# RWKV mixer: the second pair's keys computed from unrounded tokens and weights

## The chip, the cores and the metric

The kernel runs as one program on one core of a Trainium2 chip. The metric is the device time of one execution in microseconds (us); shorter is better. A core has TensorE (PE in the profile; its weight loads are PEld), VectorE (DVE), ScalarE (ACT), GpSimd (POOL) and SyncE (SP), which issues most DMAs. Each engine works through its own list in order, and the lists wait for one another through semaphores.

## The reference, cut to what matters

The program is a two-layer backbone over 256 context tokens and 256 latent tokens of width 1024. Layer 0 is a Hyena mixer and a dense SwiGLU; layer 1 is a bidirectional RWKV-7 mixer and a mixture of experts. The change is in the RWKV mixer, where the keys are one of the projections:

```python
up = jnp.pad(u, ((0, 0), (1, 1), (0, 0)))
xx = 0.5 * (up[:, :-2] + up[:, 2:]) - u
xr, xw, xk, xv, xa, xg = [u + xx * mu[j] for j in range(6)]
r = heads(xr @ w_rkv[0])
k = heads(xk @ w_rkv[1])
v = heads(xv @ w_rkv[2])
kk = l2_normalize(k * k_k.astype(F32).reshape(H, N))
...
kd = k * (1.0 + (a - 1.0) * k_a.astype(F32).reshape(H, N))
dirs.append((jnp.exp(-jnp.exp(logw)), kd, -kk, kk * a))
```

Then, for both directions and every head of width 64, a scan carries a 64 by 64 state over all tokens: `S <- S diag(w) + (S a) b^T + v k^T`, `y = S r`.

## The kernel before, in words

**Pairs.** The 16 heads are worked through as eight pairs of two heads (128 channels each); in the code `pair(i, more)` on every engine, `i` from 0 to 7, written out one after another. The keys of a pair are a product of its 1024 by 128 weights (`wst[:, 1]`, eight tiles of 128 rows) with the mixed tokens `XK` (eight tiles of 128 by 512). While pair i is worked on, the projections of pair i+1 are put between its steps; the functions for that begin with `ahead_`. A pair begins with the scores between its keys and queries (lines 1422 and 1443), goes on with the keys of the next pair (`ahead_keys`), then the inversion by levels (lines 1363 and 1374), and ends with the chain of states: seven steps of a small product on PE (line 1581) and an update on DVE (line 3010), with a tile of the next pair's values (line 1327) on PE in each step and one of `ahead_k`, `ahead_b`, `ahead_a` (lines 2872, 2876, 2880) on DVE.

**Two ways to multiply.** The first pair's keys are float32 products of `wst` and `XK` (`first_keys`, line 1272). Those of the other seven pairs use operands rounded to float32r, in two digits each: the rounded value ("high") and what it leaves of the unrounded one ("low"). Each tile takes three products: high by high, high by low, low by high (lines 1287 to 1289). ACT makes the high digit of the weights (`next_high`, line 2080), DVE their low digit (`next_low`, line 2885), once for each pair, in the pair before; for the second pair, before pair 0 begins. POOL makes the tokens' digits once: the high ones in `keys_high_digits` (line 2384), the low ones in `keys_low_digits` (line 2389). The low digits are written over `XK` itself, so `XK` is gone from then on.

**What sets the order.** Each engine's list is written out by hand. `step(engine, semaphore, name, item)` waits until the named step of that pair is done, and `one(...)` counts a step where it is issued; the table `_pair_steps` fixes the order of the names on each semaphore, and every name occurs once in each pair (where a pair has no instruction for a name, a neighbour adds two to the semaphore). PE's `ahead_keys(1)` waits for `next_low` and, tile by tile, for POOL's low digits (`digits_high`). DVE's `ahead_r` (line 2892) makes the queries that the second kind of scores (line 1443) waits for. POOL's `pair` copies gates and unit blocks (lines 2401, 2406, 2393) and, in `ahead`, makes two products (line 2379) for the next pair after DVE's `key_unit` (line 2868). SP loads a pair's weights in pieces through one queue: the keys' tiles as soon as the keys before are done (line 837), and the rest after the `gate` step.

Of the kernel before, what the change touches and what calls it, by code (L numbers as in the profile page):

```python
# [33 lines left out]
KT = D // P  # L34
# [28 lines left out]
LD_KEYS, LD_LORA, LD_VALUES, LD_QUERIES, LD_PAIR = 32, 64, 96, 128, 160  # L63
# [201 lines left out]
def one(steps, name):  # L265


    names = STEPS[steps]
    assert names[PLACE[steps] % len(names)] == name, (steps, name, names[PLACE[steps] % len(names)])
    PLACE[steps] += 1  # L270
    return 1
# [74 lines left out]
def build(nc, a, out, consts):  # L346
    ctx = ExitStack()
    with ctx, nc.allow_non_contiguous_dma(reason="a few short columns"):
        sems = {}

        def sem(name):
            if name not in sems:
                sems[name] = ctx.enter_context(nc.semaphore(name))
            return sems[name]

        arena = ctx.enter_context(nc.sbuf_tensor("arena", [P, ARENA], F32))
        bank = [ctx.enter_context(nc.psum_tensor(f"bank{i}", [P, 512], F32)) for i in range(8)]
# [144 lines left out]
        XK, XV, XR = sb(KT, T), sb(KT, T), sb(KT, SEQ)  # L502
# [13 lines left out]
        wst = sb(3, KT, P)  # L516
# [28 lines left out]
        last = mark()  # L545
# [135 lines left out]
        def settle(eng):  # L681

            eng.sem_inc(sem("settled"), 1)
# [18 lines left out]
        def step(eng, steps, name, item):  # L702

            eng.wait_ge(sem(steps), (item + 1) * len(STEPS[steps]) + STEPS[steps].index(name) + 1)
# [209 lines left out]
        def _(pe):  # L914
# [106 lines left out]
            for j, n in enumerate(ROW_FILL):  # L1021
                last = pe.transpose(bank[5][:, j * P:j * P + n], rows[0:n, j, :], ident[0:n, 0:n])
# [45 lines left out]
            for m in range(24):  # L1068
# [6 lines left out]
                for k in range(KT):  # L1075
# [5 lines left out]
                    last = pe.matmul(bank[m % 4][:, :], wl[:, k, :], uh, start=False, stop=(k == KT - 1))  # L1081
# [76 lines left out]
            for m in range(KT):  # L1158
# [8 lines left out]
                for k in range(KT):  # L1167
# [5 lines left out]
                    last = pe.matmul(bank[m % 4][:, :], wl[:, k, :], zh, start=False, stop=(k == KT - 1))  # L1173
# [33 lines left out]
            for c in range(FT // 2):  # L1207
# [3 lines left out]
                for g in range(2):  # L1211
                    for m in (4, 5, 6, 7, 0, 1, 2, 3) if c + g == 0 else range(KT):
# [8 lines left out]
                        last = pe.matmul(bank[m][:, :], wl[:, o, :], hh, start=False, stop=final)  # L1221
# [8 lines left out]
            for k in (6, 7):  # L1230
                pe.wait_ge(sem("residual_done"), 8 + k + 1)
                last = pe.matmul(b, meanm, XT[:, k, :], start=False, stop=(k == 7))
# [8 lines left out]
            for k in range(KT):  # L1241
                pe.wait_ge(sem("xm_ready"), k + 1)
                last = pe.matmul(bank[0][:, :], lw1[:, k, :], XM[:, k, :], start=(k == 0), stop=(k == KT - 1))
            last.then_inc(sem("lora_full"), 1)
            for k in range(KT):
                pe.wait_ge(sem("xm_ready"), KT + k + 1)
                last = pe.matmul(bank[1][:, :], la1[:, k, :], XV[:, k, :], start=(k == 0), stop=(k == KT - 1))
# [14 lines left out]
            mm = pe.matmul  # L1262
# [13 lines left out]
            def fill(n):  # L1276

                for _ in range(n):
                    settle(pe)

            def ahead_keys(j):
                step(pe, "ahead_vectors", "next_low", j - 1)
                settle(pe)
                for k in range(KT):
                    if j == 1:
                        pe.wait_ge(sem("digits_high"), KT + k + 1)
                    mm(bank[7][:, :], keys_w_high[:, k, :], keys_high[k], start=(k == 0), stop=False)
                    mm(bank[7][:, :], keys_w_high[:, k, :], keys_low[k], start=False, stop=False)
                    last = mm(bank[7][:, :], keys_w_low[:, k, :], keys_high[k], start=False, stop=(k == KT - 1))
                last.then_inc(sem("ahead_products"), one("ahead_products", "keys"))  # L1290
# [123 lines left out]
            def pair(i, more):  # L1414
# [23 lines left out]
                for d in range(2):  # L1438
                    for kind in range(2):
                        for c in range(4):  # L1440
                            x = (2 * d + kind) * 2 + c // 2
                            for h in range(2):
                                last = mm(bank[4 + h][hd(c % 2), x * C:x * C + C],
                                          (Bt, Kt)[kind][d][hd(h), SEQ + c * C:SEQ + c * C + C],
                                          Rt[d][hd(h), c * C:c * C + C], start=True, stop=True)
# [11 lines left out]
                            if x == 2 * NB - 1:  # L1457
                                last.then_inc(sem("pair_products"), one("pair_products", f"z_{h}"))

                if more:  # L1460
                    ahead_keys(i + 1)
                for h in range(2):
                    step(pe, "pair_copies", f"score_copy_{h}", i)
# [9 lines left out]
                for x in range(2 * NB):  # L1473
                    d, b = divmod(x, NB)
                    for h in range(2):
                        last = pe.transpose(bank[2 + h][:, x * C:x * C + C], At[d][hd(h), b * P:b * P + P], ident[hd(h), hd(h)])
# [15 lines left out]
                for t in range(SEQ // P):  # L1492
                    cs = slice(t * P, t * P + P)
                    last = mm(bank[5][:, cs], heads1, KD[:, cs], start=True, stop=True)
# [6 lines left out]
                for d in range(2):  # L1501
                    for b in range(NB):
                        for h in range(2):
                            for r in range(2):
                                last = mm(bank[2 * d + h][hd(r ^ h), b * P:b * P + P], TT[h][hd(r), d * NB + b, :],
                                          Q[hd(r), 2 * h + d, b, :], start=True, stop=True)
# [13 lines left out]
                for x in range(2 * NB):  # L1520
                    d, b = divmod(x, NB)
                    for h in range(2):
                        for s_ in range(2):
                            last = mm(bank[4 + s_][hd(h), x * C:x * C + C], Q[hd(s_), 2 * h + d, b, 0:C],
                                      Btok[d][hd(s_), b, hd(h)], start=True, stop=True)
# [4 lines left out]
                for x in range(2 * NB):  # L1530
                    d, b = divmod(x, NB)
                    if more and x == NB:
                        ahead_values(i + 1, range(1, 2))
                    for part in range(2):
                        for h in range(2):
                            for s_ in range(2):
# [3 lines left out]
                                last = mm(bank[6 + s_][hd(h), x * C:x * C + C], left, right, start=(part == 0),  # L1540
                                          stop=(part == 1), skip_group_check=True)
# [4 lines left out]
                for d in range(2):  # L1546
                    for c in range(4):
                        for h in range(2):
                            b, r = 2 + c // 2, hd(c % 2)
                            x = 2 * d + c // 2  # L1550
                            last = mm(bank[c % 2][hd(h), x * C:x * C + C], Q[r, 2 * h + d, b, 0:C],
                                      ARR[h][r, 4 * d + c // 2, :], start=True, stop=True)
                for d in range(2):
                    for part in range(2):
                        for c in range(4):
                            for h in range(2):
# [3 lines left out]
                                last = mm(bank[c % 2][hd(h), SEQ + c // 2 * C:SEQ + c // 2 * C + C], left, right,  # L1560
                                          start=(d == 0 and part == 0 and c < 2), stop=False, skip_group_check=True)
# [8 lines left out]
                for st in range(1, 8):  # L1570
# [4 lines left out]
                    for d in range(2):  # L1575
# [3 lines left out]
                        if st < 7:  # L1579
                            for h in range(2):  # L1580
                                last = mm(bank[4 + d][hd(h), 0:C], MO[hd(h), 8 * d + c, :], ST[d][hd(h), st, :],
                                          start=True, stop=True)
                            last.then_inc(sem("pair_products"), one("pair_products", f"moved_{st}_{d}"))
                        if st >= 4:
                            for h in range(2):
                                last = mm(bank[c % 2][hd(h), SEQ + (c - 4) // 2 * C:SEQ + (c - 4) // 2 * C + C],
                                          ST[d][hd(h), st, :], GT[hd(h), 4 * d + c - 4, :],
                                          start=False, stop=(st == 7 and d == 1), skip_group_check=True)
# [7 lines left out]
                for t in range(SEQ // P):  # L1596
                    cs = slice(t * P, t * P + P)
                    last = mm(bank[4][:, cs], heads64, YF[:, cs], start=True, stop=True)
# [6 lines left out]
                for t in range(SEQ // P):  # L1605
                    cs = slice(t * P, t * P + P)
                    last = mm(bank[5][:, cs], heads64, YS[:, cs], start=True, stop=True)
# [39 lines left out]
            for n in range(4, KT):  # L1647
                last = mean3(n)
            last.then_inc(sem("ln_mean"), 1)
            for k in range(KT):  # L1650
                pe.wait_ge(sem("ln_square"), 16 + k + 1)
                last = pe.matmul(bank[ln_banks(3)[1]][:, 0:SEQ], meanm, SQ[:, k, 0:SEQ], start=(k == 0), stop=(k == KT - 1))
# [3 lines left out]
            for half in range(2):  # L1656
                last = pe.matmul(bank[half][:, :], ones, diag[:, 4 * half:4 * half + 4, :], start=True, stop=True)
# [142 lines left out]
        def _(act):  # L1800
# [276 lines left out]
            def next_high(j):  # L2077
                act.wait_ge(sem("ld_pair"), (j + 1) * LD_PAIR + LD_KEYS)
                step(act, "ahead_products", "keys", j)
                act.copy(keys_w_high, wst[:, 1]).then_inc(sem("ahead_copies"), one("ahead_copies", "next_high"))  # L2080
# [42 lines left out]
            def ahead_values(j):  # L2123
                step(act, "ahead_products", "values", j)
                done = one("ahead_copies", "value_copy")
                if j == KT - 1:
                    done += one("ahead_copies", "next_high")
                act.copy(Vf, bank[2][:, :]).then_inc(sem("ahead_copies"), done)

# [90 lines left out]
            ahead_key_log(0)  # L2220
            ahead_exps(0)
            ahead_values(0)
            next_high(0)
            ahead_queries(0)
            ahead_gate(0)
            for i in range(KT - 1):
# [107 lines left out]
        def _(pool):  # L2334
# [51 lines left out]
            def keys_low_digits():  # L2386
                for k in range(KT):
                    pool.wait_ge(sem("digits_high"), k + 1)
                    pool.tensor_tensor(keys_low[k], XK[:, k, :], keys_high[k].bitcast(F32), ALU.subtract)\
                        .then_inc(sem("digits_high"), 1)  # L2390

            def unit_blocks(h):
                pool.tensor_copy(TM[h], eye32.unsqueeze(1).to_broadcast([P, 2 * NB, HC]))\
                    .then_inc(sem("pair_pool"), one("pair_pool", f"eye_{h}"))
# [28 lines left out]
            pool.wait_ge(sem("lora_full"), 3)  # L2423
            for h in range(2):
                unit_blocks(h)
            keys_low_digits()
            for i in range(KT - 1):
                pair(i, True)
            pair(KT - 1, False)
            pool.wait_ge(sem("ld_tail"), 80)  # L2430
# [55 lines left out]
        def _(dve):  # L2486
# [396 lines left out]
            def next_low(j):  # L2883
                step(dve, "ahead_copies", "next_high", j)
                dve.tensor_tensor(keys_w_low, wst[:, 1], keys_w_high.bitcast(F32), ALU.subtract)\
                    .then_inc(sem("ahead_vectors"), one("ahead_vectors", "next_low"))

            def ahead_r(j):
                step(dve, "ahead_copies", "query_copy", j)
                for d in range(2):  # L2890
                    done = one("ahead_vectors", "next_low") if d == 0 and j == KT - 1 else 0
                    dve.tensor_tensor(Rt[d], Rf, EP[d][:, seg[1]], ALU.mult)\
                        .then_inc(sem("ahead_vectors"), done + one("ahead_vectors", f"r_{d}"))

# [139 lines left out]
            for d in range(2):  # L3034
                ahead_k(0, d)
                ahead_b(0, d)
                ahead_a(0, d)
            next_low(0)
            ahead_r(0)
            for i in range(KT - 1):  # L3040
                pair(i, True)
# [207 lines left out]
```

## Time and profile before

| | us |
|---|---|
| median of 3 runs | 2353.7 (2351.63 to 2355.56) |
| the profiled execution | 2355.08 |
| its span, first to last instruction | 2353.2 |
| PE busy in the span | 2275.5 (97%) |
| DVE, ACT, POOL busy | 1569.6, 1267.3, 201.4 |

The span runs from the first to the last instruction of the profiled execution; all stretches below are counted in us from its start. The RWKV pairs lie between about 850 and 1300 us. An overlapping matmul's end is modelled, so spacing between starts says more than a single duration. Float32 products are recorded as two matmuls each.

### The profile page before, as it was taken

The page shows a single profiled execution, that of the slowest core. Times are in us where ns is not written, and L with a number is a line of the kernel's source. Part 1 is how long each engine was busy: PE and PEld are TensorE (multiplying, and loading weights), DVE is VectorE, ACT ScalarE, POOL GpSimd, SP SyncE. Part 2 cuts the span into 40 slices and gives each one's busy share as a digit, 9 for nine tenths or more (in the row PEclk, how much of TensorE's full clock was granted, in tenths as well). Part 3 has the DMA queues.
Part 4 walks back from the last instruction along what each step waited for, and adds up shares of the span by engine and source line. Part 5 has one row for each costly group of instructions (what it writes and reads, how often), then busy time and mean ns, then how long its engine had stood idle before and what let it go on. Part 6 is the DMA issues. An engine that isn't in the chain of part 4 may idle for free.

```text
span 2353.2 us, 57929 instructions
## 1 busy us (share of the span) xinstructions
PE 2275.5 (97%) x25142; PEld 1872.2 (80%) x25142; DVE 1569.6 (67%) x1784; ACT 1267.3 (54%) x1399; POOL 201.4 (9%) x200
## 2 busy tenths in 40 slices
PE   8999999999999899999998899999999999999998
PEld 4677666888888478888887688888888888888886
DVE  2544685322233676666665288888888888888888
ACT  4422024322232555555554277878787778787774
POOL 2000561100000040000001020000000000000010
PEclk9999999999999999999999999999999999999999
DMA  8556216233232521211102489999999999999994
GB/s 279 196 215 232 91 45 207 72 107 89 90 105 92 166 68 56 62 59 59 56 25 70 182 326 366 375 370 371 386 357 377 364 382 361 378 368 380 360 391 170
DMA packets 228493, 512.00 MB, mean 218 GB/s; under 512 B 15271, under 2 KB 108223, under 8 KB 228031
## 3 DMA queue, kind: packets, MB, share of 16 engines
q1 hardware_dynamic: 225470, 498.61, 58.5%
q10 hardware_dynamic: 1730, 7.10, 0.9%
q0 software_dynamic: 1152, 4.19, 0.6%
q8 instruction: 114, 1.87, 0.3%
q14 instruction: 27, 0.22, 0.0%
HBM read 492.58 MB, written 17.30 MB: 217 GB/s over the span
## 4 chain that ended last, share of the span: by engine, by line
PE 89%; DVE 4%; ACT 3%; DMA 2%; issue 1%; POOL 0%; ACTq 0%; SPq 0%; DVEq 0%
PE bank L1719 27%; PE bank L1749 13%; PE bank L1202 4%; PE bank L1203 3%; PE bank L1204 3%; PE bank L1108 2%; PE bank L1079 2%; PE bank L1080 2%; PE bank L1081 2%; PE bank L1327 2%; PE bank L1363 2%; PE bank L1220 2%; PE bank L1219 2%; PE bank L1221 2%; PE bank L1374 2%
## 5 line engine op out<-in xcount | busy, mean ns | idle before, releaser
L3121 DVE TENSOR_TENSOR w_low<-expert_w,w_high 128x1792 fp32r<-128x1792 f32 (+2 forms) x384 | 771.8, 2024 | 120.8 <-ACT w_high L2283 118.1
L2283 ACT CAST w_high<-expert_w 128x1792 fp32r<-128x1792 f32 (+2 forms) x384 | 652.0, 1701 | 217.0 <-PE bank L1719 144.5
L1719 PE MATMUL bank<-w_high,xg_high 128*128 128x448 f32 x1024 | 294.2, 368 | 4.0 <-DVE xg_low L3111 4.0
L1719 PE MATMUL bank<-w_high,xg_low 128*128 128x448 f32 x1024 | 293.1, 367 | 0.0
L1719 PE MATMUL bank<-w_low,xg_high 128*128 128x448 f32 x1024 | 293.1, 367 | 0.0
L1719 PEld LDWEIGHTS bank<-w_high,xg_high 128*128 128x128 f32 x1024 | 191.6, 189 | 21.3 <-DVE xg_low L3111 4.1
L1719 PEld LDWEIGHTS bank<-w_high,xg_low 128*128 128x128 f32 x1024 | 192.8, 188 | 16.9
L1719 PEld LDWEIGHTS bank<-w_low,xg_high 128*128 128x128 f32 x1024 | 192.9, 188 | 15.8
L1749 PE MATMUL bank<-w_high,hid_high 128*128 128x512 f32 x448 | 175.8, 392 | 0.0
L1749 PE MATMUL bank<-w_high,hid_low 128*128 128x512 f32 x448 | 174.9, 390 | 0.0
L1749 PE MATMUL bank<-w_low,hid_high 128*128 128x512 f32 x448 | 174.7, 390 | 0.0
L1202 PE MATMUL bank<-u_high,ring_high 128*128 128x512 f32 x352 | 139.3, 396 | 1.9 <-DVE u_low L2764 1.9
L1203 PE MATMUL bank<-u_low,ring_high 128*128 128x512 f32 x352 | 139.0, 395 | 0.0
L1204 PE MATMUL bank<-u_high,ring_low 128*128 128x512 f32 x352 | 138.4, 393 | 0.0
L2783 DVE TENSOR_TENSOR arena<-arena,bank 128x512 f32 (+1 forms) x22 | 15.1, 687 | 127.5 <-ACT arena L2019 127.5
L2019 ACT ACTIVATE arena<-bank 128x512 f32<-128x512 f32 x22 | 13.2, 599 | 158.8 <-PE bank L1204 158.8
L1749 PEld LDWEIGHTS bank<-w_high,hid_low 128*128 128x128 f32 x448 | 84.1, 188 | 17.8
L1749 PEld LDWEIGHTS bank<-w_low,hid_high 128*128 128x128 f32 x448 | 84.2, 188 | 16.9
L1749 PEld LDWEIGHTS bank<-w_high,hid_high 128*128 128x128 f32 x448 | 84.2, 188 | 16.7
L2480 POOL DMA_INDIRECT arena<-slot_rows,arena x4 | 8.3, 2086 | 871.9 <-POOLq L2475 864.4
L1935 ACT ACTIVATE arena<-bank,arena 128x512 f32<-128x512 f32 x24 | 16.5, 688 | 120.2 <-PE bank L1081 120.2
L1202 PEld LDWEIGHTS bank<-u_high,ring_high 128*128 128x128 f32 x352 | 66.5, 189 | 17.9 <-issue 2.7
(442 smaller groups left out, 4063.8 us busy)
## 6 DMA issues: line engine op xcount, KB each, us to landing
expert_w<-in_moe_w_dram SPq DMA_DIRECT2D x128, 1792.0 KB, 9.7
expert_w<-in_moe_w_dram SPq DMA_DIRECT2D x32, 2048.0 KB, 10.6
arena<-in_mod_w_dram SPq DMA_DIRECT2D x48, 1024.0 KB, 8.3
expert_w<-in_moe_w_dram SPq DMA_DIRECT2D x32, 1536.0 KB, 10.3
arena<-in_ffn_w_dram SPq DMA_DIRECT2D x44, 512.0 KB, 5.1
slot_rows<-arena SPq DMA_DIRECT2D x25, 512.0 KB, 5.5
arena<-in_hy_w_in_dram SPq DMA_DIRECT2D x12, 1024.0 KB, 5.3
arena<-in_rw_w_rkv_dram SPq DMA_DIRECT2D x48, 256.0 KB, 2.9
```

The costliest lines, as they stand in the source:

```text
L1079: pe.matmul(bank[m % 4][:, :], wh[:, k, :], uh, start=(k == 0), stop=False)
L1080: pe.matmul(bank[m % 4][:, :], wh[:, k, :], ul, start=False, stop=False)
L1081: last = pe.matmul(bank[m % 4][:, :], wl[:, k, :], uh, start=False, stop=(k == KT - 1))
L1108: last = pe.matmul(bank[2 * part + f][:, :], fwd[:, tt, (2 * part + f) * P:(2 * part + f + 1) * P], ZT[:, 2 * s + tt, half * 512:half * 51 ...
L1202: pe.matmul(bank[b + h][:, :], wh[:, c, :], uh, start=(k == 0), stop=False)
L1203: pe.matmul(bank[b + h][:, :], wh[:, c, :], ul, start=False, stop=False)
L1204: last = pe.matmul(bank[b + h][:, :], wl[:, c, :], uh, start=False, stop=(k == KT - 1))
L1219: pe.matmul(bank[m][:, :], wh[:, o, :], hh, start=first, stop=False)
L1719: last = pe.matmul(bank[b0 + v][:, 0:EH], x[:, k, :], w_[:, kk, v * EH:v * EH + EH], start=(k == 0 and x is XGH and w_ is wh), stop=(k == ...
L1749: last = pe.matmul(bank[4 + i_][:, :], x[:, f, :], w_[:, f - 4 * half, :], start=(c == 0 and f == 0 and x is HTH and w_ is wh), stop=(c == ...
L2283: act.copy(high_piece(kind, n), piece(kind, ering[q % ERN], n // 2, n % 2))\
L3121: dve.tensor_tensor(piece(kind, low[s], n // 2, n % 2), piece(kind, ering[s], n // 2, n % 2), high_piece(kind, n).bitcast(F32), ALU.subtract)\
```

## The change

The second pair's keys (made during pair 0) are now products of `wst` and `XK` as they are, two matmul records for each of the eight tiles, in the new PE function `second_keys`. The split of that pair's weights, `next_high(0)` on ACT and `next_low(0)` on DVE, is gone; neighbouring instructions add the missing counts. POOL makes the tokens' low digits after its list for pair 0, ahead of its list for pair 1; the high ones are made where they were. PE's wait for the low digits stands ahead of the third pair's keys.

```diff
+            def second_keys():
+                pe.wait_ge(sem("ld_pair"), LD_PAIR + LD_KEYS)
+                step(pe, "ahead_copies", "rate_sig_0", 0)
+                for k in range(KT):
+                    last = mm(bank[7][:, :], wst[:, 1, k, :], XK[:, k, :], start=(k == 0), stop=(k == KT - 1))
+                last.then_inc(sem("ahead_products"), one("ahead_products", "keys"))
+
             def ahead_keys(j):
                 step(pe, "ahead_vectors", "next_low", j - 1)
+                if j == 2:
+                    pe.wait_ge(sem("digits_high"), 2 * KT)
                 settle(pe)
                 for k in range(KT):
-                    if j == 1:
-                        pe.wait_ge(sem("digits_high"), KT + k + 1)
...
-                if more:
+                if i == 0:
+                    second_keys()
+                elif more:
                     ahead_keys(i + 1)
...
             def ahead_values(j):
                 step(act, "ahead_products", "values", j)
                 done = one("ahead_copies", "value_copy")
-                if j == KT - 1:
+                if j in (0, KT - 1):
                     done += one("ahead_copies", "next_high")
...
             ahead_values(0)
-            next_high(0)
             ahead_queries(0)
...
+            pair(0, True)
             keys_low_digits()
-            for i in range(KT - 1):
+            for i in range(1, KT - 1):
                 pair(i, True)
...
-                    done = one("ahead_vectors", "next_low") if d == 0 and j == KT - 1 else 0
+                    done = one("ahead_vectors", "next_low") if d == 0 and j in (0, KT - 1) else 0
...
-            next_low(0)
             ahead_r(0)
```

## Rows read from the trace of the kernel before

**Rows 1.** The page: the chain that ended last, by engine (share of the span).
```profile
PE 89%; DVE 4%; ACT 3%; DMA 2%; issue 1%; POOL 0%; ACTq 0%; SPq 0%; DVEq 0%
```
**Rows 2.** Timeline into pair 0: start, us, engine, line, operation [idle, releaser].
```profile
844.74 1.33 DVE L2872 TENSOR_TENSOR arena<-arena 128x512 f32<-128x512 f32 x1
846.05 1.04 ACT L2080 CAST keys_w_high<-arena 128x1024 fp32r<-128x1024 f32 x1
848.28 0.37 ACT L2132 COPY arena<-bank 128x256 f32<-128x256 f32 x1 [1.19 <-PE bank L1341]
848.79 12.56 POOL L2389 TENSOR_TENSOR keys_low<-arena,keys_high 128x512 fp32r<-128x512 f32 x8
849.29 1.75 DVE L2876 TENSOR_TENSOR arena<-arena 128x512 f32<-128x512 f32 x1
850.96 1.75 DVE L2880 SCALAR_TENSOR_TENSOR arena<-arena 128x512 f32<-128x512 f32 x1
852.63 2.29 DVE L2885 TENSOR_TENSOR keys_w_low<-arena,keys_w_high 128x1024 fp32r<-128x1024 f32 x1
852.86 3.69 PE L1422 MATMUL bank<-arena 64*64 64x64 f32 x128 [3.15 <-DVE arena L2880]
854.85 2.89 DVE L2892 TENSOR_TENSOR arena<-arena 128x256 f32<-128x256 f32 x2
857.85 1.98 PE L1443 MATMUL bank<-arena 64*64 64x64 f32 x64 [1.30 <-issue]
866.66 1.45 PE L1363 MATMUL bank<-arena 32*32 32x32 f32 x128
```
**Rows 3.** Busy time by stretch, columns as in the first row.
```profile
core 0: us, PE busy (x) PEld busy (x) DVE busy (x) ACT busy (x) POOL busy (x), PEclk, DMA share, GB/s
849.80:852.00 2.20, 0.00 (x0) 0.00 (x0) 2.20 (x2) 0.32 (x1) 2.20 (x2) 1.00 0.22 60
852.00:862.20 10.20, 8.05 (x198) 7.32 (x199) 9.89 (x13) 1.17 (x2) 10.20 (x10) 0.50 0.28 80
1292.30:1302.50 10.20, 5.21 (x290) 4.87 (x291) 3.13 (x7) 0.23 (x1) 1.03 (x1) 1.00 0.48 157
```
**Rows 4.** Timeline into pair 1: the same operations.
```profile
912.35 1.22 DVE L2885 TENSOR_TENSOR keys_w_low<-arena,keys_w_high 128x1024 fp32r<-128x1024 f32 x1
914.27 0.76 DVE L2892 TENSOR_TENSOR arena<-arena 128x256 f32<-128x256 f32 x2 [0.70 <-ACT arena L2132]
915.61 2.09 PE L1422 MATMUL bank<-arena 64*64 64x64 f32 x128
917.52 1.11 PE L1443 MATMUL bank<-arena 64*64 64x64 f32 x64
918.57 0.51 PE L1287 MATMUL bank<-keys_high,keys_w_high 128*128 128x512 f32 x1
924.37 1.45 PE L1363 MATMUL bank<-arena 32*32 32x32 f32 x128
```
**Rows 5.** Timeline, the first pair's keys.
```profile
819.92 7.11 PE L1272 MATMUL bank<-arena 128*128 128x512 f32 x16
```
**Rows 6.** Timeline, POOL and DVE in pair 0's chain of states.
```profile
899.35 2.94 POOL L2379 TENSOR_TENSOR arena<-arena 128x512 f32<-128x512 f32 x2 [14.53 <-DVE arena L2868]
901.48 1.36 DVE L2876 TENSOR_TENSOR arena<-arena 128x512 f32<-128x512 f32 x1
903.15 0.67 DVE L2880 SCALAR_TENSOR_TENSOR arena<-arena 128x512 f32<-128x512 f32 x1
905.15 0.52 DVE L3010 SCALAR_TENSOR_TENSOR arena<-bank,arena 128x64 f32<-128x64 f32 x2 [0.34 <-PE bank L1581]
905.58 0.68 DVE L2876 TENSOR_TENSOR arena<-arena 128x512 f32<-128x512 f32 x1
906.85 0.52 DVE L3010 SCALAR_TENSOR_TENSOR arena<-bank,arena 128x64 f32<-128x64 f32 x2 [0.58 <-PE bank L1581]
908.55 0.52 DVE L3010 SCALAR_TENSOR_TENSOR arena<-bank,arena 128x64 f32<-128x64 f32 x2 [0.58 <-PE bank L1581]
```
## The prediction

> **What bounds the kernel now.** I read the page's chain first: 89% of the chain that ended last is PE and only 4% DVE [rows 1]. So an edit pays if it takes time from PE, or takes away a wait in which PE stands still; time saved on ACT, DVE or POOL alone pays nothing. Then I read the timeline where the change works, the start of pair 0, and beside it the same operations at the start of pair 1, where nothing of the first pair's special work runs. Last come the stretches with the granted clock.
>
> Pair 0's scores start at 852.86, after 3.15 us in which PE is idle and waits for DVE's `ahead_a` (L2880); the inversion by levels starts at 866.66, 13.80 us later [rows 2]. In pair 1 the same work takes 924.37 - 915.61 = 8.76 us [rows 4]. The 5.04 us of difference have two parts. One is a second wait of 1.30 us ahead of L1443 (857.85), for DVE's L2892, which ends at 857.74 because L2885 (2.29 us) stands ahead of it [rows 2]. The other is the clock: from 852.0 to 862.2 the granted clock is 0.50, the 1.2 GHz level, after a stretch in which PE did nothing, and 1.00 (2.4 GHz) ahead of that [rows 3]. The scores take 3.69 us there against 2.09 us in pair 1 [rows 2, 4].
>
> Why is DVE late? While POOL makes the low digits (12.56 us from 848.79), the two-operand DVE operations on 128x512 in SBUF take 1.75 us (L2876, L2880) [rows 2] against 0.68 and 0.67 alone [rows 6]; the weights' low digit takes 2.29 against 1.22, and the pair of L2892 2.89 against 0.76 [rows 2, 4]. DVE and POOL slow each other.
>
> **The change part by part.** I sum against the profiled execution, 2355.08 us (2353.2 of span and 1.9 around it). It stands 1.4 above the median, 2353.7, so I take my difference off both.
>
> *POOL's low digits leave the start of pair 0.* L2876 and L2880 go from 1.75 each to 0.68 and 0.67: 2.15 us. They are what PE waits for, so the scores start at about 852.86 - 2.15 = 850.7. PE's idle gap shrinks from 3.15 to 1.0 us [rows 2, 6].
>
> *The split of pair 1's weights goes.* On ACT, `next_high` (1.04 us at 846.05) is followed by a wait of 1.19 us for PE ahead of L2132: ACT gains nothing that anybody waits for [rows 2]. On DVE, L2885 goes. L2892 then follows L2880 and ends at about 850.5 + 0.76 = 851.3, long before the scores do; the wait of 1.30 us ahead of L1443 is gone, and nothing takes its place [rows 2, 4].
>
> *The keys' product changes kind.* Before, from the first key product to the levels: 924.37 - 918.57 = 5.80 us at full clock, for 24 products [rows 4]. Unrounded, the first pair's keys show 16 matmul records over 7.11 us at full clock [rows 5]. So PE pays +1.3 us. PE's new waits cost nothing: ACT splits the second pair's weights at 846.05, so they have landed by then, and L2872 at 844.74 already works with what `rate_sig_0` gave [rows 2]. The Trainium skill would price this higher: "FP8 and Floating Point Precision", section "TensorE Precision Notes", has true float32 as four passes through the array. Four passes against three of the same length would add 5.80 / 3 = 1.9 us, an estimate; by the rows it is 1.3, and I go by the rows.
>
> *The clock.* With a gap of 1.0 us in place of 3.15 I expect the clock to stay up. For it: between 1292.3 and 1302.5 PE is busy only 5.21 of 10.2 us and the clock stays at 1.00 [rows 3]. Then the stretch from the scores to the levels is pair 1's 8.76 with the dearer keys, 8.76 + 1.3 = 10.06 us: the levels start at 850.7 + 10.1 = 860.8 in place of 866.66. The gain by there is **5.9 us**. The levels themselves ran at full clock already.
>
> *The low digits come back later.* In POOL's list they now stand behind pair 0's L2379 (899.35 to 902.29) and ahead of pair 1's copies [rows 6]. All times here are those of before; the whole moves by the gain. Eight subtractions, 12.56 us [rows 2], from 902.3 to 914.9: right over the chain of states. There DVE has, in each step, one operation of the `ahead` kind and two small L3010, and slack of 0.34, 0.58 and 0.58 us ahead of the last three steps [rows 6]. Four `ahead` operations lie wholly in the new overlap (903.15 to 908) and the rest of one in part: L2876 at 901.48 took 1.36 with POOL beside it for 0.8 us and would take 1.75, +0.39. The price of each of the four has two ends: 1.33 us as L2872 took at 844.74 beside L2379 [rows 2], so +0.65; or 1.75 as beside the low digits themselves, +1.07. I take 1.75, since it is the same POOL operation. L3010 reads one operand from PSUM and is 64 wide; it stays as it is (the pairs beginning at 905.15, 906.85 and 908.55 take 0.52 each [rows 6]), though if it doubled too it would cost some 0.5 us in each of four steps, 2 us more, the upper end. Sum: 0.39 + 4 x 1.07 - (0.34 + 0.58 + 0.58) = **+3.2 us**. Lower end: 4 x 0.65 - 1.5 = +1.1. PE's value tiles in these steps do not hide it: PE waits for each state in list order, and the slack taken off is all that they left.
>
> The Trainium skill's rule is against the change here: "GPSIMD Engine Reference", section "8. Key points", says that GpSimd shares its SBUF interfaces with VectorE, and contention meets DVE instructions with two SBUF inputs. The trace agrees (1.75 against 0.68 us). By the rule L3010, with one input in PSUM, is spared; without any contention the digits would cost nothing here.
>
> *Behind the chain of states.* DVE's `next_low(1)` (L2885, 912.35) and L2892 come as the digits end, so at 912.35 + 3.2 = 915.6 they find POOL idle [rows 4]. If they did not, L2892 would still have 917.52 - 915.03 = 2.5 us before L1443 needs it. Pair 2's keys wait for all sixteen digit counts, at 918.57 at the earliest; the last comes at 914.9. POOL's copies for pair 1 queue behind the digits, but their input (L2892, 915.03) is no earlier [rows 4]. SP: pair 2's key weights may load when pair 1's keys are done, some 6 us sooner than before; they are needed half a pair later. No DMA is added or moved in a list.
>
> Net: -5.9 + 3.2 = -2.7 us: 2355.1 -> 2352.4 for a profiled execution like this one, **2351.0 us** as a median.
>
> **The rivals.**
>
> *A. The clock falls all the same.* PE still stands idle for 1.0 us. Suppose it falls at 852.0 and returns at 862.2 as before. The scores then start at 850.7, are 1.3 / 2.09 = 62% done by 852.0, and the rest takes 0.38 x 3.69 = 1.4, L1443 1.98 [rows 2, 4]: the keys start at 855.4. Sixteen records at half clock are 0.86 us each (twice 0.43, from 7.11 / 16.5), so 7.9 are done by 862.2 and the other 8.1 take 3.5: the levels start at 866. The gain is 0.7 and the digits still cost 3.2: +2.5 us, **2356.2**, slower than before. It decides if the clock falls before some 857: each us at half clock costs half a us, and 5.4 us of it eat the 2.7. For it: it fell here once. Against: the gap that it followed was three times as long.
>
> *B. The later overlap is nearly free.* If DVE's operations take 1.33 beside POOL and slack hides more, the cost is 1.1 or less: -5.9 + 1.1 = -4.8, **2348.9**; with no cost at all 2347.8. For it: the row at 844.74. Against: two rows of 1.75 beside the very operation that moves.
>
> *C. The later overlap is dearer,* L3010 too: -5.9 + 5.2 = -0.7, **2353.0**. The change then only moves the wait from one end of pair 0 to the other. Against it: one input of L3010 is in PSUM.
>
> **How the numbers follow.** The forecast has 0.50, A 0.15, B 0.20, C 0.15. A measurement of this kernel can tell about 0.2% (4.7 us) from no change. The forecast, C and A lie within; of B about three quarters, and of the forecast's spread (an earlier clock change elsewhere moves a run by some us, as the runs' 3.9 us show) a sixth, lie beyond 4.7 us: faster 0.24. Slower by that much needs A and C together, or a wait that I don't see: 0.05. Same 0.71. The range runs from B without cost to the near side of A: 2347.7 to 2355.2.
>
> **What would show it right or wrong.** Right: the scores of pair 0 start 1.0 us behind PE's gate products; the clock stays 1.00 from 850 to 862; L2876 and L2880 there take 0.7 us; the key stretch takes 7.1 us; the scores of pair 0 to the levels take 10.1. In the chain of states the `ahead` operations take 1.75 beside line 2389's low digits, and from the levels of pair 0 to those of pair 1 are 57.7 + 3.2 us where there were 57.7. Wrong: a clock of 0.50 in pair 0 (A), `ahead` operations of 1.3 or less (B), L3010 over 0.5 us for one (C), or pair 1's L1443 waiting for L2892.

## The result, and the profile after

| | before | after |
|---|---|---|
| median, us | 2353.7 (5 runs, 2351.6 to 2355.88) | 2341.03 (5 runs, 2339.31 to 2342.84) |
| ratio | | 0.995, 95% interval 0.994 to 0.9961 |
| profiled execution, us | 2355.08, span 2353.2 | 2339.31, span 2337.5 |

The change made the kernel faster by 9 to 14 us by the interval. I had forecast 2351.0 with a range from 2347.7 to 2355.2, and 0.71 for no change that can be measured: wrong.

The timeline of the changed kernel into pair 0 (columns as in [rows 2]); line numbers behind 1285 are 7 to 9 higher than before:

```profile
843.70 0.88 DVE L2881 TENSOR_TENSOR arena<-arena 128x512 f32<-128x512 f32 x1
844.45 0.48 PE L1361 MATMUL bank<-arena 32*128 32x128 f32 x2
844.50 0.68 DVE L2885 TENSOR_TENSOR arena<-arena 128x512 f32<-128x512 f32 x1
845.11 0.68 DVE L2889 SCALAR_TENSOR_TENSOR arena<-arena 128x512 f32<-128x512 f32 x1
845.71 0.75 DVE L2901 TENSOR_TENSOR arena<-arena 128x256 f32<-128x256 f32 x2
845.93 2.09 PE L1429 MATMUL bank<-arena 64*64 64x64 f32 x128 [1.00 <-DVE arena L2889]
847.82 1.14 PE L1450 MATMUL bank<-arena 64*64 64x64 f32 x64
848.89 7.13 PE L1285 MATMUL bank<-arena 128*128 128x512 f32 x16
855.95 1.45 PE L1370 MATMUL bank<-arena 32*32 32x32 f32 x128
```

DVE's two operations take 0.68 us each where they took 1.75 [rows 2]; PE's gap is 1.00 us where it was 3.15; L1450 waits for nothing; from the scores to the levels it is 855.95 - 845.93 = 10.02 us where it was 13.80. The stretch of that by the clock (columns as in [rows 3]):

```profile
845.90:856.00 10.10, 10.07 (x212) 5.93 (x215) 5.68 (x13) 1.17 (x2) 1.09 (x3) 1.00 0.33 95
```

The clock stays up. The chain of states of pair 0, with POOL's low digits now beside it:

```profile
887.78 2.94 POOL L2387 TENSOR_TENSOR arena<-arena 128x512 f32<-128x512 f32 x2 [14.01 <-DVE arena L2877]
890.68 12.09 POOL L2397 TENSOR_TENSOR keys_low<-arena,keys_high 128x512 fp32r<-128x512 f32 x8
891.58 1.36 DVE L2889 SCALAR_TENSOR_TENSOR arena<-arena 128x512 f32<-128x512 f32 x1
893.25 1.36 DVE L2881 TENSOR_TENSOR arena<-arena 128x512 f32<-128x512 f32 x1
894.54 0.47 DVE L3019 SCALAR_TENSOR_TENSOR arena<-bank,arena 128x64 f32<-128x64 f32 x2
894.92 1.37 DVE L2885 TENSOR_TENSOR arena<-arena 128x512 f32<-128x512 f32 x1
896.60 1.37 DVE L2889 SCALAR_TENSOR_TENSOR arena<-arena 128x512 f32<-128x512 f32 x1
901.64 2.22 DVE L2894 TENSOR_TENSOR keys_w_low<-arena,keys_w_high 128x1024 fp32r<-128x1024 f32 x1
903.77 0.74 DVE L2901 TENSOR_TENSOR arena<-arena 128x256 f32<-128x256 f32 x2
```

The `ahead` operations take 1.36 us where they took 0.67 and 0.68 [rows 6], not the 1.75 that I had taken.

Where the time went, by the starts of the scores in each profile:

| us | before | again (e5) | after | again (e6) |
|---|---|---|---|---|
| start to PE's gap ahead of pair 0 | 849.7 | 845.1 | 844.9 | 847.1 |
| PE's gap | 3.15 | 3.14 | 1.00 | 1.00 |
| pair 0, scores to levels | 13.80 | 13.78 | 10.02 | 10.02 |
| pair 0, levels to pair 1's scores | 48.95 | 48.43 | 49.13 | 49.48 |
| pair 1's scores to pair 7's | 346.0 | 347.9 | 341.9 | 342.3 |
| pair 7's scores to the end | 1091.6 | 1092.8 | 1090.5 | 1094.0 |

The second, third, fourth and fifth row differ by more than their spread; their means sum to 2.1 + 3.8 - 0.6 + 4.8 = 10.1 us, within the interval. The first row, in which the two profiles first shown differ by 4.8 us, varies by almost that between executions of one kernel (849.7 and 845.1). So half of the gain, 4.8 us, lies in pairs 1 to 6, where the change added one wait, for the low digits in pair 1, and altered no operation.

### The profile page after: what moved, and what is told of

The parts are those of the page before. It is cut to its first block, busy times and chain, and to the rows that moved or that the text cites. A ratio compares the mean times of both kernels' runs of the same rounds, so it can differ in the third digit from the quotient of the medians.

```text
span 2337.5 us, 57912 instructions
## 1 busy us (share of the span) xinstructions
PE 2269.2 (97%) x25134; PEld 1866.1 (80%) x25134; DVE 1567.0 (67%) x1783; ACT 1266.0 (54%) x1398; POOL 200.1 (9%) x200
## 4 chain that ended last, share of the span: by engine, by line
PE 89%; DVE 4%; ACT 3%; DMA 2%; issue 1%; POOL 0%; ACTq 0%; SPq 0%; DVEq 0%
PE bank L1728 27%; PE bank L1758 13%; PE bank L1202 4%; PE bank L1203 4%; PE bank L1204 3%; PE bank L1108 2%; PE bank L1079 2%; PE bank L1334 2%; PE bank L1080 2%; PE bank L1081 2%; PE bank L1370 2%; PE bank L1220 2%; PE bank L1219 2%; PE bank L1221 2%; PE bank L1381 1%; PE bank L945 1%
## 5 line engine op out<-in xcount | busy, mean ns | idle before, releaser
L1728 PEld LDWEIGHTS bank<-w_high,xg_high 128*128 128x128 f32 x1024 | 191.6, 189 | 21.2 <-DVE xg_low L3119 4.1
## 6 DMA issues: line engine op xcount, KB each, us to landing
expert_w<-in_moe_w_dram SPq DMA_DIRECT2D x32, 1536.0 KB, 10.1
```

The costliest lines, as they stand in the source:

```text
L1728: last = pe.matmul(bank[b0 + v][:, 0:EH], x[:, k, :], w_[:, kk, v * EH:v * EH + EH], start=(k == 0 and x is XGH and w_ is wh), stop=(k == ...
```

## The experiments

### The place of PE's program (e1, e2)

The change takes 24 products with two instructions each (48) and puts 8 with four (32) in their place. From there on PE's program stands 16 instructions earlier. e1 is the changed kernel with these 16 given back as empty semaphore increments:

```diff
                 last.then_inc(sem("ahead_products"), one("ahead_products", "keys"))
+                fill(16)
```

> The changed kernel with 16 empty semaphore increments on PE behind the second pair's keys, so that PE's program is again as long as before from pair 1 on (the change took 16 instructions out of it). Theory P (place in the program: the later pairs run faster only because PE's instructions stand 16 places earlier): the starts of the scores of pair 1 and pair 7 lie 346 us apart again, as before, not 342; median some 4 us above the changed kernel's 2341.0, about 2345. Rival Q (the later pairs gained by something else): 342 us stay, median about 2341.5.

Measured: 347.5 us from pair 1 to pair 7; ratio 0.9987 (0.9974 to 1.0001), median 2348.1. P held. The median was put at 2345.

e2 is the kernel before with 16 of its empty increments ahead of pair 0 gone:

```diff
-                    if j == 0 and k < KT - 1:
+                    if j == 0 and k < 3:
                         fill(FIRST_FILL)
```

> The kernel before with 16 of its 28 empty increments between the first pair's value tiles taken out, so that PE's program from pair 0 on stands 16 places earlier, as the changed kernel's does. Nothing of the change is in it. Theory P: pair 1 to pair 7 takes 342 us in place of 346, median about 2349.5. Rival Q: 346 us and 2353.7 stay. The clock of 1.2 GHz in pair 0 stays under both.

Measured: 343.8 us; ratio 0.9976 (0.9965 to 0.9986), median 2347.1. A kernel without any part of the change is 0.24% faster. P had put 342 us and Q 346: 343.8 lies nearer to P, and below both measurements of the kernel before (346.0 and 347.9). Sums over pairs 1 to 6, by the starts of PE's groups (the n products are line 1540 of the kernel before, the g products lines 1551 and 1560):

| us | before, e5 | e1 | e2 | after, e6 |
|---|---|---|---|---|
| n products to g products | 21.7, 22.1 | 21.2 | 18.5 | 18.5, 18.5 |
| within the g products | 2.9, 2.9 | 2.9 | 4.3 | 4.7, 4.3 |
| chain of states | 59.3, 59.3 | 59.3 | 57.3 | 56.8, 57.3 |
| n products to the queries behind the chain, all | 97.7, 98.2 | 97.3 | 94.3 | 94.3, 94.3 |
| the rest of the six pairs | 248.3, 249.7 | 250.2 | 249.6 | 247.6, 248.1 |

The fourth row follows the placement in both directions and hardly varies otherwise: 94.2 to 94.3 us also in e3, e4, e7 and e8, which have the new placement. That is 3 to 4 us. The last row does not follow it, and lies between 247.2 and 249.1 us in those four. So the placement accounts for 3.7 of the 4.8 us; the other 1.1 is no more than the rest varies by between profiles.

PE's waits in the stretch of pairs 1 to 6, the same wait in four kernels (us in total, times, longest). Before:

```profile
PE bank L1581 <- DVE arena L3010: 3.1, 6, 0.5
PE bank L1540 <- issue: 1.4, 3, 0.5
```

e1 (the change, PE's program put back):

```profile
PE bank L1591 <- DVE arena L3020: 3.1, 6, 0.5
PE bank L1550 <- issue: 1.0, 3, 0.4
```

After:

```profile
PE bank L1590 <- DVE arena L3019: 0.8, 3, 0.3
```

e2 (the kernel before, shifted):

```profile
PE bank L1581 <- DVE arena L3010: 1.1, 3, 0.5
```

"issue" is a wait for which this view names no releaser. In the kernel before, the stretch from the n to the g products takes 3.2 to 3.9 us in each pair; in the other placement it takes 3.08 in all, and a smaller gap stands in the g products. The chain of states behind it is 2.0 to 2.5 us shorter, and the wait for L3010 shrinks from 3.1 to 0.8 us; how the one leads to the other was not followed.

**What these waits end with.** The DMA view has a queue of the kind "instruction" (packets, MB, share of 16 engines; the whole execution of e10):

```profile
q8 instruction: 114, 1.87, 0.3%
```

Each of its packets is 16,384 bytes. Beside the waits, the packets of this queue stand as follows. One of the gaps in the n products of the kernel before:

```profile
1241.00 1.15 PE L1540 MATMUL bank<-arena 64*64 64x64 f32 x60
1242.69 0.33 PE L1540 MATMUL bank<-arena 64*64 64x64 f32 x4 [0.54 <-issue]
```

A packet runs from 1240.4 to 1241.3 us, and PE goes on 1.4 us behind its end. The fourteen profiles hold 41 waits of PE for "issue" of 1.5 us or more between 840 and 1320 us. Every one ends 1.2 to 1.6 us after the end of such a packet, and the packet starts within 1.0 us of the wait's start. Of all 99 such waits of 0.4 us or more, 94 end in that interval. Three of the other five are the waits ahead of L1443 in before, e5 and e2, which end 0.1 us behind DVE's L2892. By these times, the waits that the placement moves are waits for a packet of the program's instructions.

### The gap and the clock (e3, e8)

e3 makes DVE late by one memset, with POOL idle:

```diff
                 ahead_b(0, d)
+                if d:
+                    dve.memset(Q.rearrange("p a b c -> p (a b c)"), 0.0)
                 ahead_a(0, d)
```

> The changed kernel with one memset of 2048 columns (about 2 us) on DVE ahead of the first pair's a_1, so that PE again stands idle about 3.1 us ahead of pair 0's scores. Theory K (the clock fell because of the long gap): the granted clock falls to 0.5 in pair 0, scores to levels take 13 to 14 us in place of 10.1, median 2341.0 + 2 + 3 to 4 = about 2346.5. Rival L (the clock's fall had nothing to do with the gap): scores to levels stay at 10.1, median about 2343.

The timeline of e3 at pair 0's scores:

```profile
847.85 3.31 PE L1429 MATMUL bank<-arena 64*64 64x64 f32 x128 [3.07 <-DVE arena L2889]
```

Two stretches of e3 by the clock, columns as in [rows 3]:

```profile
847.20:850.60 3.40, 2.75 (x104) 2.79 (x108) 1.72 (x5) 0.00 (x0) 1.08 (x3) 0.50 0.29 82
850.60:859.00 8.40, 8.40 (x116) 4.30 (x108) 4.57 (x10) 1.17 (x2) 0.00 (x0) 1.00 0.23 65
```

The gap is back at 3.07 us and the clock falls with it, but for 3.4 us only: scores to levels 11.24 us, +1.2. The median is 2345.8 (ratio 0.9967, 0.9955 to 0.9979). K held in kind; the fall cost 1.2 us where I had put 3 to 4.

e8 adds eight subtractions on POOL at the digits' old place, their results used by nobody, and leaves the weight split out. The moved digits stay where the change put them:

```diff
+            pool.wait_ge(sem("digits_high"), KT)
+            for k in range(KT):
+                pool.tensor_tensor(GT.rearrange("p c t -> p (c t)"), XK[:, k, :], keys_high[k].bitcast(F32), ALU.subtract)\
+                    .then_inc(sem("digits_high"), 1)
+                pool.wait_ge(sem("digits_high"), KT + k + 1)
             pair(0, True)
             keys_low_digits()
```

> The changed kernel with eight more subtractions of 128x512 on POOL where the low digits were made before (into a buffer that is overwritten later), beside the moved ones. Theory C (contention with POOL made PE's gap, and the gap the fall of the clock): DVE's two operations ahead of the scores take 1.75 us each again, the gap is 3.1 us, the clock falls in pair 0 for 3.4 to 10.2 us, scores to levels 11.2 to 13; pair 0 starts 2.1 us later, median 2341 + 2.1 + 1.2 to 3 = about 2345. Rival (DVE was late for its own removed subtraction): the gap stays 1.0 us and the median 2341.

The timeline of e8 ahead of pair 0's scores:

```profile
844.69 1.75 DVE L2890 TENSOR_TENSOR arena<-arena 128x512 f32<-128x512 f32 x1
846.36 1.75 DVE L2894 SCALAR_TENSOR_TENSOR arena<-arena 128x512 f32<-128x512 f32 x1
848.25 3.08 PE L1429 MATMUL bank<-arena 64*64 64x64 f32 x128 [3.14 <-DVE arena L2894]
```

The stretch behind the gap in e8, columns as in [rows 3]:

```profile
849.10:852.40 3.30, 3.30 (x136) 3.30 (x130) 3.12 (x5) 0.56 (x1) 3.06 (x4) 0.50 0.42 125
```

C held: both DVE operations at 1.75 us, a gap of 3.14 us, clock 0.50 for 3.4 us, 11.58 us to the levels; ratio 0.9975 (0.9964 to 0.9985), median 2346.7, where 2345 was put.

In before, e5 and e2 the clock was down for 10.2 us, in e3 and e8 for 3.4. All five have the gap. The first three also have a second wait of PE, 1.3 us ahead of L1443 while the clock is down, for DVE's weight split under POOL's load. None of the nine profiles with a gap of 0.9 to 1.0 us (after, e1, e4, e6, e7, e9 to e12) has a fall at this place. The length of one gap does not decide alone, though: in pair 7 of the kernel before, PE waits 2.95 us (until 1297.48) and the clock stays at 1.00 [rows 3]; at the same place in e5 it waits 2.12 us and the clock is 0.50 from 1294.5 to 1297.7.

### The weight split alone (e7)

```diff
             ahead_values(0)
+            act.wait_ge(sem("ld_pair"), LD_PAIR + LD_KEYS)
+            act.copy(keys_w_high, wst[:, 1]).then_inc(sem("lora_taken"), 1)
...
+            dve.wait_ge(sem("lora_taken"), 5)
+            dve.tensor_tensor(Q.rearrange("p a b c -> p (a b c)")[:, 0:KT * P], wst[:, 1].rearrange("p a b -> p (a b)"),
+                              keys_w_high.bitcast(F32).rearrange("p a b -> p (a b)"), ALU.subtract)
             ahead_r(0)
```

> The changed kernel with the second pair's weight split done as before (ACT's cast, DVE's subtraction), its result used by nobody (the low digit goes to a buffer that is overwritten later). Theory S (the split alone was worth nothing once POOL's digits are gone): DVE's subtraction takes 1.22 us, L1443's counterpart waits 0 to 0.3 us, scores to levels 10.0 to 10.3, pair 0 59.2, median 2341. Rival: the split held the scores up, +1.2 us or more in pair 0.

The timeline of e7 at the same place:

```profile
844.72 1.21 DVE L3050 TENSOR_TENSOR arena<-arena,keys_w_high 128x1024 f32<-128x1024 f32 x1
844.95 2.09 PE L1429 MATMUL bank<-arena 64*64 64x64 f32 x128 [1.00 <-DVE arena L2891]
846.83 1.14 PE L1450 MATMUL bank<-arena 64*64 64x64 f32 x64
```

S held: 1.21 us, no wait, pair 0 59.14 us, median 2341.1. With POOL's load present the split is worth something: from the scores to the levels, before has 13.80 us and e8, with no split but dearer keys, 11.58.

### The digits elsewhere (e4)

```diff
+                if i == 0:
+                    step(pool, "ahead_products", "keys", 1)
+                    keys_low_digits()
                 if more:
                     for h in range(2):
                         pool.wait_ge(sem("level_products"), level_product(i, LOOPED, 1, h))
...
-            pair(0, True)
-            keys_low_digits()
-            for i in range(1, KT - 1):
+            for i in range(KT - 1):
```

> The changed kernel with POOL's low digits made right behind the second pair's key product, during the levels of pair 0, in place of behind pair 0's list. Theory D (the digits cost only what they lengthen DVE's two-operand work in the chain of states): the chain of states of pair 0 loses about 0.9 us, nothing is added during the levels, whose DVE operations read PSUM or one operand; median about 2340. Rival: the unit blocks behind the digits come late or the levels' DVE operations slow down, +1 us or more, 2342 or above.

The timeline of e4, the digits beside the levels and two operations of the chain of states:

```profile
856.70 9.86 POOL L2397 TENSOR_TENSOR keys_low<-arena,keys_high 128x512 fp32r<-128x512 f32 x8 [8.38 <-PE bank L1285]
892.37 0.68 DVE L2890 SCALAR_TENSOR_TENSOR arena<-arena 128x512 f32<-128x512 f32 x1
893.36 0.67 DVE L2882 TENSOR_TENSOR arena<-arena 128x512 f32<-128x512 f32 x1
```

D held: beside the levels the digits take 9.86 us in place of 12.09, and in the chain of states DVE's operations are at 0.68 again. Levels to the next scores takes 48.24 us in place of 49.13 (49.48 in e6): beside the levels the digits cost 0.9 to 1.2 us less than in the chain of states. The stretch is 48.2 to 48.6 us in e9, e11 and e12 too, which have the digits at the same early place, and 48.9 to 49.5 in e3, e7 and e8, which have them late. Median 2339.4, ratio 0.9942 (0.992 to 0.9964). That is the lowest of all; against the changed kernel, 2341.0 and 2343.3 in its two measurements, the gain in the whole time is within the spread.

### Repeats (e5, e6)

e5 and e6 are the two kernels once more, with no edit that changes their programs.

> The kernel before, unchanged, for a second trace. If the 4.8 us by which the two profiled executions already differ ahead of PE's gap (849.7 against 844.9) is the spread between executions, this one's gap may begin anywhere from 845 to 850; if it is the change's, it begins at 849 or later. Both theories of the later pairs: 346 to 347.5 us from pair 1 to pair 7, and clock 0.5 in pair 0.

> The changed kernel, unchanged, for a second trace: 59.2 us of pair 0, 341.5 to 344 from pair 1 to pair 7, clock 1.00 throughout pair 0; start of PE's gap anywhere from 844 to 849 if that is spread.

Measured: e5 347.9 us in the pairs (346 to 347.5 was put), gap from 845.1, clock 0.50 for 10.2 us in pair 0, median 2353.15. e6 342.3 us, clock 1.00 in pair 0, gap from 847.1, median 2343.3, ratio 0.9954 (0.9938 to 0.9971). The part ahead of pair 0 is spread.

### How far placement goes (e9 to e12)

All four are e4 with another number of empty increments on PE ahead of pair 1: e9, e10 and e12 add them behind the second pair's keys, e11 takes 16 from between the first pair's value tiles, as e2 does.

> The kernel with the early digits and 8 empty increments on PE behind the second pair's keys, half of the 16 that brought the slow placement back. If placement decides step by step of a few instructions, the sum over pairs 1 to 6 of the stretch from the n products to the g products lies between 18.5 and 21.2 us or at one of them; 342 to 347 us from pair 1 to pair 7.

> As before with 32 empty increments: a second step beyond the slow placement. If the effect repeats with the distance, the stretches may be back at 18.5; if longer programs are merely slower, 21 to 22 or more stays and pair 1 to pair 7 takes 346 us or more.

> The kernel with the early digits and 16 fewer empty increments between the first pair's value tiles: another 16 places earlier than the changed kernel. If earlier were simply better, pair 1 to pair 7 would take some 338 us and the median 2335; if the placement only matters against fixed points, 342 or worse.

> The kernel with the early digits and 4 empty increments on PE. Between 0 and 8 increments the n-to-g stretches of pairs 1 to 6 step from 18.5 to 21.6 us and the chain of states falls from 57.3 to 56.3. If the two steps lie apart, 4 increments may keep 18.5 with 56.8 or less: 341 us from pair 1 to pair 7 and a median of 2339 or less. If each stall only changes its place, 342 to 344 us and about 2341 to 2343.

| | e11: -16 | e4: 0 | e12: +4 | e9: +8 | e10: +32 |
|---|---|---|---|---|---|
| median, us | 2346.4 | 2339.4 | 2344.4 | 2344.4 | 2366.0 |
| pair 1 to pair 7 | 347.2 | 342.1 | 343.5 | 344.2 | 361.5 |
| n to g products, pairs 1 to 6 | 18.5 | 18.5 | 18.5 | 21.6 | 20.1 |
| chain of states | 57.5 | 57.3 | 56.9 | 56.3 | 59.1 |
| levels to the turns | 78.9 | 73.2 | 73.3 | 73.7 | 92.0 |

Neither "earlier is better" nor a steady price: each stall has its own positions. e11's 347.2 us rules out "earlier is better"; its extra 5 us stand in waits of 0.8 to 1.1 us in the level loop. e9's 344.2 us lies in the range put, its 21.6 us above the 21.2 that I had as the upper end. e10's 20.1 us fits neither of its two cases. For e12, 343.5 us is my second case, and the median lies above the 2343 put with it; its profiled execution was late ahead of pair 0 (scores at 852.4). e10 shows the dearest case, in the level loop of every pair, and the clock falls in each of these waits or within 1.6 us behind it. Its timeline on PE in pair 2:

```profile
978.92 1.35 PE L1382 MATMUL bank<-arena 32*32 32x32 f32 x123
982.61 0.32 PE L1382 MATMUL bank<-arena 32*32 32x32 f32 x5 [2.33 <-issue]
984.93 1.94 PE L1382 MATMUL bank<-arena 32*32 32x32 f32 x128
988.78 1.52 PE L1382 MATMUL bank<-arena 32*32 32x32 f32 x128
```

PE's longest wait of e10 over pairs 1 to 6 (in total, times, longest, us):

```profile
PE bank L1382 <- issue: 13.3, 6, 2.4
```

A group of 128 equal small products stops behind its 123rd for 2.3 us and waits for no engine. The level loop is a loop in the program too: its four passes run the same instructions. The long wait stands in the first pass in each of the pairs 0 to 6 (1.7 to 2.9 us), and the passes behind it have none above 0.6 us. The instruction packets beside it, us from the start of the span:

| pair of e10 | packet | PE's wait |
|---|---|---|
| 1 | 920.3 to 921.3 | 920.2 to 922.6 |
| 2 | 980.0 to 981.2 | 980.3 to 982.6 |
| 4 | 1101.0 to 1102.0 | 1101.0 to 1103.4 |
| 6 | 1222.0 to 1222.8 | 1222.2 to 1224.4 |

Behind the packet in pair 2 the next one starts at 994.6, past the end of the loop: its later passes ran without one.

## Why the prediction was wrong

**POOL's digits leave the start: right.** Forecast -2.15 us and a gap of 1.0; measured 3.15 to 1.00. e8 brings the gap back with POOL's load alone.

**The wait ahead of L1443 and the clock: right.** Forecast 10.06 us from scores to levels at full clock; measured 10.02. The dearer keys were forecast at +1.3: 855.95 - 848.89 = 7.06 against 5.80, +1.26. Rival A (the clock falls all the same) came true in none of the nine profiles with the short gap. The row that I argued from was weaker than I took it: it is one execution, and in e5, the same kernel, the clock did fall at that place (1294.5 to 1297.7). Expecting no fall was in part luck.

**"The low digits come back later", +3.2 us: mis-sized.** From the levels to the next scores the profiles of after and e6 are 0.6 us longer on average than those of before and e5, but that has the new placement in it. At equal placement it is 1.2 to 1.7 with the old one (e1's 50.12 against 48.95 and 48.43) and 1.1 to 1.4 with the new one (49.13 and 49.48 against e2's 48.04), less than half of the 3.2. I multiplied by the 1.75 us from a place where DVE issues such operations back to back. In the chain of states they alternate with L3010, and took 1.36, near the other bound (1.33); that the alternation is the reason was not varied by itself. With steps of 1.67 us, about PE's own 1.70, little was left to wait for. The lower end of the sum, +1.1, was about right. This was rival B, at 0.20.

**The step that failed was the scope of the sum.** It held pair 0 alone and took pairs 1 to 7 as they were, a term of nothing. Pairs 1 to 6 gave 4.8 us, 3.7 of them in the stretches that follow PE's placement. That has nothing to do with contention or the clock, on which the sum was built: e1 gives the gain back with 16 empty instructions, and e2 gets it for the old kernel by taking 16 away. The keys' product was priced by its time on PE, and its 16 instructions fewer were not looked at as a shift of everything behind against the packets in which the instructions arrive. Rows of the kernel before hinted at it: PE's waits for "issue" within a group of equal products.

With the old placement the change itself is worth what e1 shows in the stretches: 2.2 (gap) + 3.8 (to the levels) - 1.4 (levels to the next scores, 50.12 against a mean of 48.69) = 4.6 us, and 0.13% (-0.01% to 0.26%) in the whole time. With the new placement, against e2, it is 2.2 + 3.7 - 1.3 = 4.6 us too. My 2.7 us had the right sign for it, and the 1.9 us between them are the digits' term.

What stays open: that PE stops for packets of its instructions is shown by their times, but why a packet comes in time at one placement and late at another is not. Nor is it clear why a fall of the clock lasted 10.2 us in three profiles and 3.4 in two: the second wait of PE goes with it in all five, and was not varied alone.

## What to carry to other kernels

In a long unrolled program on PE such as this one, an edit that changes the number of instructions can move the stalls behind it: look for packets of the instruction queue 1.2 to 1.6 us ahead of the end of a wait for "issue", repeat the measurement with empty instructions that keep the length, before the gain or the loss is put down to the edit, and try a few lengths for their own sake. Compare stretch by stretch in the untouched part as well; a difference there of the same sign in each repetition is no noise. Here work for POOL with two SBUF operands was cheaper beside DVE work that reads PSUM, and DVE's slowdown beside it has to be read from a place with the same alternation of operations.

## What was not expected of the hardware

Sixteen instructions of position are worth 3 to 5 us of 346 on PE, and 32 more cost 19 us (e10 against e4), with stalls of up to 2.9 us in the first pass of a loop that was not changed. Each stall of 1.5 us or more ended 1.2 to 1.6 us after a packet of 16,384 bytes on the instruction queue. The same DVE operation beside the same POOL operation took 1.75 us back to back and 1.36 us between small operations on PSUM. POOL's eight subtractions took 12.09 us beside DVE's SBUF work and 9.86 beside its PSUM work.
